# Attention buffers in dead memory, an earlier first FFN slot, and two whole-block tiles in six up groups

### What is the reference?

```python
x = x + jnp.concatenate([o_a, o_b, o_c, o_d], axis=-1) @ w_out
h = rmsnorm(x, norm2_g)
gate, val = jnp.split(causal_dwconv(h @ ffn_w_up, ffn_conv_w), 2, axis=-1)
return x + (jax.nn.silu(gate) * val) @ ffn_w_down     # D_FF = 2816; a last rmsnorm follows
```

### What does the change do?

- The MLA keys and values (`k96`, `mlav`) move from the buffer `spare` into parts of the GDN memory of pair 0; the blocks of pair 1 are laid out in another order, and the three buffers of probabilities are `rows`, `misc` and `rstd`.
- `spare` (16 KB per partition) becomes the slot of the first FFN unit, loaded ahead of unit `U_LATE`; the order of the other FFN slots and what frees them change with it.
- Down parts 0 to 2 come one up group sooner; parts 3 to 5 come after the last up group.
- Two of four tiles are wide in the up groups 0 to 5, instead of one of four in the groups 0 to 7.
- The first up group starts on the first half of the scaled columns, and the scaling is interleaved with the residual addition. The matmuls of the row squares move into that group.
- WEAVE is reordered in its middle: `mk1` earlier, `zm` later, `mlak0`, `y.0` and `out.0` earlier among them.

```diff
--- before.py
+++ after.py
@@ -67,11 +67,11 @@
 WEAVE = """
 m1.0.1 bt gkk.1 lt0 m2.0.1 lt1 uA:4 gkq.1 uA m1.0.2 lt2 gv.1 lt3 krope.0 uB:2 m2.0.2 uB:2 m1.1.0 uB:2
 m1.0.3 uB:2 m1.1.1 z.0 su m2.0.3 m2.1.1 z.1 cq m1.0.4 horner.0 mk0:1 m1.1.2 mk0:2 m2.0.4 mk0:1 m2.1.2 mk0:1
-m1.0.5 mk0:1 m1.1.3 mk0:2 m2.0.5 css m2.1.3 bu.0 yt.0 kvss m1.1.4 bu.1 zm:1 guw.0 zm:1 m2.1.4 zm:1 gpt.0 zm m1.1.5 scan.0 rec.0.0 mk1:2
-m2.1.5 scan.1 rec.0.1 mk1:1 yt.1 scan.2 mk1:1 rec.0.2 mk1:1 cqn.0 guw.1 rec.0.3 mk1:1 rec.0.4 mk1:2 rec.0.5 mlaq gpt.1 y.0 rec.0.6 gelu.0 mlak0 rec.1.0
-mlak1 rec.1.1 kcopy.0 glu.0 glu.1 mlavA gws.0 rec.1.2 mlavB gfin.0 rec.1.3 gout.0 score.0 rec.1.4 gfac.0
-score.1 rec.1.5 gouT.0 score.2 diag.0 rec.1.6 out.2 gws.1 out.3 gfin.1 gout.1 gfac.1
-pt.0 diag.1 score.3 out.0 pt.1 pv.0 gouT.1 diag.2 score.4 out.1 pt.2 pv.1 diag.3 score.5
+m1.0.5 mk0:1 m1.1.3 mk0:2 m2.0.5 css m2.1.3 bu.0 yt.0 kvss m1.1.4 bu.1 mk1:3 m2.1.4 guw.0 mk1:3 m1.1.5 cqn.0 mk1:2 gpt.0 scan.0
+m2.1.5 rec.0.0 zm:2 yt.1 scan.1 rec.0.1 zm scan.2 rec.0.2 guw.1 rec.0.3 mlak0 rec.0.4 y.0 rec.0.5 mlaq gpt.1 rec.0.6 gelu.0 mlak1 gws.0 rec.1.0 glu.0 gfin.0 rec.1.1
+mlavA rec.1.2 glu.1 gout.0 mlavB kcopy.0 rec.1.3 score.0 gfac.0 rec.1.4 score.1 out.2 gouT.0 rec.1.5 score.2
+rec.1.6 diag.0 out.3 gws.1 out.0 gfin.1 gout.1 gfac.1
+pt.0 diag.1 score.3 pt.1 pv.0 gouT.1 diag.2 score.4 out.1 pt.2 pv.1 diag.3 score.5
 pt.3 pv.2 diag.4 score.6 out.4 pt.4 pv.3 diag.5 score.7 out.5
 pt.5 pv.4 diag.6 pt.6 pv.5 diag.7 pt.7 pv.6 out.6 pv.7 out.7
 """
@@ -103,13 +103,14 @@
 U_FFN0 = U_OUT0 + 2
 DPU = 4
 DOWNS = -(-JF // DPU)
-FFN_ORDER = [("up", 0), ("up", 1)]
-for _n in range(DOWNS):
-    FFN_ORDER += [("up", _g) for _g in (2 * _n + 2, 2 * _n + 3) if _g < UPG] + [("down", _n)]
+FFN_ORDER = [("up", 0)]
+for _n in range(3):
+    FFN_ORDER += [("up", 2 * _n + 1), ("up", 2 * _n + 2), ("down", _n)]
+FFN_ORDER += [("up", _g) for _g in range(7, UPG)] + [("down", _n) for _n in range(3, DOWNS)]
 UNITS = U_FFN0 + len(FFN_ORDER)
 WARM = 3
 UPW = 96
-WIDE, WIDE_GROUPS = 1, 8
+WIDE, WIDE_GROUPS = 2, 6
 WUQ, WUKV, WGLU = 2 * D, 3 * D, 3 * D + 512
 
 
@@ -321,14 +322,14 @@
 
         blocks_of, stack_of = [], []
         for p in range(PAIRS):
-            at, b, s = 0, {}, {}
-            for n in ("KN", "LT", "KW", "KD"):
-                b[n] = gdn[p][:, at:at + 2 * L].rearrange("p (c a i) -> p c a i", c=NCH, a=2)
-                at += 2 * L
-            for n in ("QD", "ATT"):
-                b[n] = gdn[p][:, at:at + 2 * QT].rearrange("p (c a i) -> p c a i", c=QC, a=2)
-                at += 2 * QT
-            BLOCKED = at
+            at, b, s = 3 * L * p, {}, {}
+            order = ("KN", "LT", "KW", "KD") + ("QD", "ATT")
+            for n in order[4 * p:] + order[:4 * p]:
+                w = QT if n in ("QD", "ATT") else L
+                b[n] = gdn[p][:, at:at + 2 * w].rearrange("p (c a i) -> p c a i", c=w // CH, a=2)
+                at += 2 * w
+            BLOCKED = 4 * 2 * L + 2 * 2 * QT
+            at %= GDN
             for n in ("DT", "M1", "U"):
                 s[n] = gdn[p][:, at:at + L].rearrange("p (c i) -> p c i", c=NCH)
                 at += L
@@ -358,10 +359,9 @@
         apart = s5buf[:, 2 * ST * WIN:3 * ST * WIN].rearrange("p (f m t) -> p f m t", f=2, m=4)
         rot4 = rotated.rearrange("p r (s t) -> p r s t", s=ST)
 
-        late = spare[:]
-        k96 = late[0:MLA_QK, 0:H * L].rearrange("p (h t) -> p h t", h=H)
-        mlav = late[:, H * L:H * L + D].rearrange("p (b n) -> p b n", b=BLK)
-        prob = [late[0:WIN, H * L + D + L * b:H * L + D + L * b + L] for b in range(PROBS - 1)] + [rows[0:WIN, :]]
+        k96 = gdn[0][0:MLA_QK, 2 * L:2 * L + H * L].rearrange("p (h t) -> p h t", h=H)
+        mlav = gdn[0][:, BLOCKED:BLOCKED + D].rearrange("p (b n) -> p b n", b=BLK)
+        prob = [t[0:WIN, :] for t in (rows, misc, rstd)]
         ropet = utok[:].rearrange("p b n -> p (b n)").rearrange("p (m t) -> p m t", m=2)
         x2T = utok[:].rearrange("p b n -> p (b n)")[:, 0:KD * WIN].rearrange("p (k t) -> p k t", k=KD)
 
@@ -375,8 +375,9 @@
         slots = [[ring[:, r, :]] for r in range(RING)] + [[hT[:].rearrange("p k t -> p (k t)")[:, 0:UNIT]], [rot[:], s5w[:, 0:2 * D]]]
         slots += [[arena[:, UNIT * n:UNIT * n + UNIT]] for n in range(4)] + [[spare[:]]]
         S_FRAME, S_S5, S_GDN, S_S5BUF, S_SPARE = RING, RING + 1, RING + 2, RING + 5, RING + 6
-        FFN_SLOTS = [S_FRAME, S_S5, S_S5BUF, U_LATE % RING, S_GDN, S_GDN + 1, S_GDN + 2, U_OUT0 % RING, S_SPARE,
+        FFN_SLOTS = [S_SPARE, S_FRAME, S_S5, S_S5BUF, U_LATE % RING, S_GDN + 2, U_OUT0 % RING, S_GDN, S_GDN + 1,
                      (U_OUT0 + 1) % RING]
+        LOADS = [*range(1, U_LATE), U_FFN0, *range(U_LATE, U_FFN0), *range(U_FFN0 + 1, UNITS)]
 
         ps = ctx.enter_context(nc.psum_tensor("ps", [P, 8 * L], F32))
 
@@ -548,8 +549,9 @@
 
             if turn[u] > 1:
                 return UNIT_FREE[max(v for v in range(u) if slot_of[v] == slot_of[u])]
-            first = {S_FRAME: [done("mk1")], S_SPARE: [(pv_done, 2 * H)], S_S5: [(y_ps, 1)], S_S5BUF: [(y_ps, 1)]}
-            first.update({S_GDN + n: [(late_dve[p], MIXED) for p in range(1 if n == 0 else PAIRS)] for n in range(3)})
+            first = {S_FRAME: [done("mk1"), done("zm")], S_S5: [(y_ps, 1)], S_S5BUF: [(y_ps, 1)],
+                     S_GDN: [(sc_ps, 2 * H)], S_GDN + 2: [(kv_ps[1], NCH - 1)],
+                     S_GDN + 1: [(late_dve[0], MIXED), (late_dve[1], MIXED), (pv_done, 2 * H)]}
             return first.get(slot_of[u], [])
 
         def head_of(u):
@@ -590,11 +592,11 @@
                 sp.dma_start(slot(0)[:, D * m:D * m + D], a["weights"][0][:, D * m:D * m + D]).then_inc(first_loaded[m], 16)
             sp.dma_start(const[:], a["constants"]).then_inc(s_const, 16)
             sp.dma_start(slot(0)[:, 3 * D:], a["weights"][0][:, 3 * D:]).then_inc(loaded(0)[0], 16)
-            for u in range(1, UNITS):
+            for u in LOADS:
 
                 for s, n in slot_free(u):
                     sp.wait_ge(s, n)
-                if u == U_FFN0 + 1:
+                if u == U_FFN0 + 3:
 
                     sp.wait_ge(*used("mlaq"))
                     sp.dma_start(x2T.rearrange("p k t -> p (k t)"), a["window"]).then_inc(s_win, 16)
@@ -607,7 +609,7 @@
                         sp.dma_start(piece[:, 0:m], a["weights"][u][:, n * i:n * i + m]).then_inc(loaded(u)[0], 16)
                 if u == U_FFN0 + len(FFN_SLOTS):
 
-                    sp.wait_ge(kv_ready, 1)
+                    sp.wait_ge(pT_ps, 2 * H)
                     for hf in range(2):
                         sp.dma_start(gain[OWN * hf:OWN * hf + OWN, :],
                                      a["gain"][:, L * hf:L * hf + L].broadcast_to([OWN, L])).then_inc(s_gain, 16)
@@ -974,26 +976,34 @@
                     ins.then_inc(pv_done, 1)
 
 
-            pe.wait_ge(h2_ready, 2)
+            pe.wait_ge(h2_ready, 1)
             pe.wait_ge(cols_clear, 1)
+
+            def row_squares():
+
+                pe.wait_ge(x2_sq, 1)
+                for k in range(KD):
+                    ins = mm(bank(6, WIN), ones[:], x2_squares[:, k], k == 0, k == KD - 1)
+                ins.then_inc(row_ps, 1)
 
             def up_group(g, u):
                 pe.wait_ge(*loaded(u))
-                if g == 1:
-
-                    pe.wait_ge(x2_sq, 1)
-                    for k in range(KD):
-                        ins = mm(bank(6, WIN), ones[:], x2_squares[:, k], k == 0, k == KD - 1)
-                    ins.then_inc(row_ps, 1)
                 if g >= 2:
                     pe.wait_ge(up_scaled, g - 1)
-                for m in range(4):
-                    for k in range(KD):
-                        w = weights_at(u, L * k + P * m, P)
-                        if m < WIDE and g < WIDE_GROUPS:
-                            ins = mm(bank(4 + g % 2, UPW, UPW * m), w, h2T[:, k], k == 0, k == KD - 1)
-                        else:
-                            ins = strips(bank(4 + g % 2, WIN, UPW * m), w, h2T[:, k, 0:WIN], k == 0, k == KD - 1)
+                halves_of_k = [range(KD // 2), range(KD // 2, KD)] if g == 0 else [range(KD)]
+                for ks in halves_of_k:
+                    if g == 0 and ks[0]:
+                        pe.wait_ge(h2_ready, 2)
+                    for m in range(4):
+                        if m == 2 and ks[0]:
+                            row_squares()
+                        for k in ks:
+                            w = weights_at(u, L * k + P * m, P)
+                            start, stop = k == 0 and (g > 0 or m == 0), k == KD - 1 and (g > 0 or m == 3)
+                            if m < WIDE and g < WIDE_GROUPS:
+                                ins = mm(bank(4 + g % 2, UPW, UPW * m), w, h2T[:, k], start, stop)
+                            else:
+                                ins = strips(bank(4 + g % 2, WIN, UPW * m), w, h2T[:, k, 0:WIN], start, stop)
                 ins.then_inc(up_done, 1)
 
```

(16 more changed lines are left out.)

### What did one profiled run look like?

How to read it: one execution, slowest core, us unless ns; L and a number is a source line. 1 busy time by engine, 2 the same in 40 slices (tenths; PEclk the granted TensorE clock), 3 DMA queues, 4 the chain that set the end, 5 groups by cost and what they waited for, 6 DMA issues and landing times.

```text
span 317.6 us, 8718 instructions; the slowest of 8 cores (313.3 to 317.6 us)
## 1 busy us (share of the span) xinstructions
PE 294.0 (93%) x3860; PEld 211.6 (67%) x3860; DVE 139.7 (44%) x354; ACT 112.3 (35%) x243; POOL 58.0 (18%) x122
## 2 busy tenths in 40 slices
PE   6899999997999999999999998999798798979992
PEld 2234644576788889666895664667797678776760
DVE  1697849740561519524209433444105232222531
ACT  2525762644422030323354277234232111111322
POOL 9320195149301002500312500000000000000000
PEclk9799999999999999999999999799999899997999
DMA  6999524070000043700015079999999999993001
GB/s 105 317 350 363 178 57 208 3 264 0 2 2 0 2 130 140 264 2 2 2 39 230 17 286 316 334 338 338 350 338 340 321 351 336 336 333 123 2 2 33
DMA packets 6404, 56.84 MB, mean 179 GB/s; under 512 B 864, under 2 KB 864, under 8 KB 2912
## 3 DMA queue, kind: packets, MB, share of 16 engines
q1 hardware_dynamic: 6368, 56.30, 52.4%
HBM read 56.03 MB, written 0.26 MB: 177 GB/s over the span
## 4 chain that ended last, share of the span: by engine, by line
PE 75%; ACT 7%; DVE 5%; DMA 5%; issue 4%; SPq 3%; DVEq 0%; ACTq 0%
PE ps L623 71%; DMA const<-constants 5%; PE ps L728 3%; SPq L585 2%; DVE gkv L1323 2%; ACT L1039 1%; ACT arena L1046 1%; PE ps L694 1%; DVE magz L1648 1%; DVE smx L1614 0%; ACT spare L1260 0%; ACT L1245 0%; ACT L1241 0%; ACT L1125 0%; DVE rows L1454 0%
## 5 line engine op out<-in xcount | busy, mean ns | idle before, releaser
L623 PE MATMUL ps<-hT,ring 128*64 128x66 f32 (+2 forms) x432 | 74.7, 349 | 3.3 <-DMA ring<-weights 2.3
L623 PEld LDWEIGHTS ps<-hT,ring 128*64 128x64 f32 (+1 forms) x432 | 34.4, 153 | 32.3 <-issue 21.7
L623 PEld LDWEIGHTS ps<-arena 128*64 128x64 f32 (+1 forms) x828 | 32.9, 142 | 11.8 <-issue 9.0
L623 PE MATMUL ps<-arena 128*64 128x64 f32 (+1 forms) x828 | 37.7, 231 | 0.3 <-ACT arena L1046 0.3
L623 PE MATMUL ps<-ring,hT 128*128 128x256 f32 x128 | 30.2, 385 | 0.0
L623 PEld LDWEIGHTS ps<-ring,hT 128*128 128x128 f32 x128 | 23.6, 190 | 4.9 <-issue 1.7
L1293 ACT ACTIVATE magz<-const,vec 128x64 f32<-128x64 f32 x44 | 11.7, 336 | 42.5 <-DVE const L1642 42.5
L623 PE MATMUL ps<-mok,arena 128*64 128x66 f32 (+1 forms) x592 | 23.3, 227 | 2.5 <-issue 2.5
L623 PEld LDWEIGHTS ps<-mok,arena 128*64 128x64 f32 (+1 forms) x592 | 22.4, 142 | 4.5 <-issue 4.0
L1648 DVE SCALAR_TENSOR_TENSOR magz<-const,vec,magz 128x64 f32<-128x64 f32 x88 | 18.2, 279 | 13.3 <-ACT magz L1293 13.3
L1512 DVE TENSOR_TENSOR arena<-ps,const 128x512 f32<-128x512 f32 x12 | 8.3, 690 | 35.5 <-PE ps L623 35.5
(11 more groups left out here) (298 smaller groups left out, 434.5 us busy)
## 6 DMA issues: line engine op xcount, KB each, us to landing
ring<-weights SPq DMA_DIRECT2D x11, 2048.0 KB, 18.1
arena<-weights SPq DMA_DIRECT2D x7, 2048.0 KB, 20.0
hT<-weights SPq DMA_DIRECT2D x2, 2048.0 KB, 15.1
hT<-frame SPq DMA_DIRECT2D x8, 256.0 KB, 8.2
ring<-weights SPq DMA_DIRECT2D x4, 512.0 KB, 10.0
rot<-weights SPq DMA_DIRECT2D x2, 1024.0 KB, 14.8
s5w<-weights SPq DMA_DIRECT2D x2, 1024.0 KB, 17.1
spare<-weights SPq DMA_DIRECT2D x1, 2048.0 KB, 17.8
```

The lines of the kernel that those rows point to most:

```text
L623: return pe.matmul(out, lhsT, rhs, start=start, stop=stop)
```

### How long did it take before?

| | before |
|---|---|
| median of 3 runs | 318.82 us |
| the profiled execution | 319.52 us |
| span of its slowest core | 317.6 us |
| PE busy | 294.0 us (93%) |
| PEld busy | 211.6 us (67%) |
| DVE busy | 139.7 us (44%) |
| ACT busy | 112.3 us (35%) |
| POOL busy | 58.0 us (18%) |
| HBM read | 56.03 MB |

### What happened to the run time?

New time over old: 0.9902, so faster.

The changed kernel takes 316.18 us (median of 14 runs, 313.58 to 317.10) beside 319.45 us for the kernel before in the same series: a ratio of 0.9902, 95% interval 0.9877 to 0.9927, or 3.3 us less. Ratios leave out the executions in which one die ran slower at a lower clock, so they can differ a little from the quotient of two medians.

What follows compares the result with a forecast made beforehand. From the FFN's start TensorE, not the weights, was taken as the bound, interrupted by gaps of late instructions. Terms 4.1 - 5 - 2 - 1 = -3.9 us gave 314.9 us, range 311 to 320.5.

Steps and rivals of the forecast that it cites:

- The forecast counts nothing for the reordered attention and recurrence steps, as TensorE is busy there before and after: Ahead of the FFN: no gain counted for the reordered steps, since TensorE is busy before and after.
- Wide tiles cost 4.1 us: FFN up groups: a wide tile costs 1.03 us (4.98 against 3.95), so 12 instead of 8 cost +4.1 us.
- The gaps come from weights crowding out instructions, and nearly close: 7 us back: FFN: instructions arrive late behind weights; 5 of 6.75 us of gaps and 2 of 3 us of slow matmuls come back.
- The slot filled ahead ends the stream some 4 us sooner: FFN weight loads: filling a slot ahead ends the queue's saturation some 4 us sooner, helping the gaps nearly close.
- The rival, that the gaps come with the instructions whatever the pace,: FFN: gaps come per instruction block and stay, leaving only 4.1 - 1.0, about 322 us; slower overall was given 0.14.
- The halved start of the first up group, 1.0 us: Start of FFN: beginning on half the scaled columns removes most of the 1.22 us gap before it, -1.0 us.
- The second wide tile as such: FFN up groups: two-wide groups take 6 us, 254 records about 16 us; +4.1 us of tiles against 5 us of gaps.

Runs made afterwards that it cites:

- quiet queue: The kernel before, each FFN unit's load moving an eighth of its bytes, FFN matmuls reading part of a w_out unit, same instructions and waits: 310.62 us, one execution.

### Why the number was right and several of its steps were not

The forecast was 314.9 us, 3.9 less than before; measured were 3.3 less. That the two are so close is luck. The forecast put 2.9 us of gain into the FFN, which is as long as before (80.5 and 80.8 us), and nothing into the reordered steps, which brought 4.1 us: the two misses cancel.

- **The main cause of the outcome.** The FFN starts 4.7 us sooner (229.0 to 224.3, medians of the cores) and stays as long. The new order of the attention and recurrence steps makes 4.1 of those 4.7 us by itself (224.9 us with the order alone). With it go TensorE's pauses of 1.0 and 0.8 us at 191 and 199 us, and a fall of the granted clock to half behind them on six of eight cores. But the order alone made the FFN 3.6 us longer (84.1 us), mainly by gaps in which TensorE's instructions had not arrived. The rest of the change, two wide tiles, the slot filled ahead, the moved down parts and the halved start, takes those back: the gaps fall from 7.6 us with the order alone to 2.9 with both. How much each of these four gives was tested for the first two only.
- **Two halves, one gain.** Neither half of the change is needed for the result. The order alone took 0.9896 of the time before, all but the order 0.9922, both together 0.9902. All but the order gains in the FFN, as forecast (78.0 for 80.5 us); with the new order that gain is gone.
- **What the pauses do.** With two matmuls put into the pauses of the kernel before and nothing else changed, the clock fell on one core instead of six, and the first transposed softmax came 2.5 us sooner (206.0 to 203.5). On two cores of the kernel before the same pauses left the clock up, so they don't bring it down alone. And the FFN started only 0.4 us sooner, the time was the same (1.0008), as gaps of issue of 1.1 us came in. So the pauses account for the clock, but the 4.1 us of the order are not shown to be the clock's alone.
- **The forecast counts nothing for the reordered attention and recurrence steps, as TensorE is busy there before and after.** This is the step that failed. Busy time does not show the clock: on core 3 TensorE was busy in all 13 us from 200 to 213, at a mean clock of 0.74 that rose to 1.00 with the change. The order was worth 4.1 us ahead of the FFN.
- **Wide tiles cost 4.1 us.** Mis-sized: the difference of two durations (4.98 and 3.95) was taken for every tile, while start to start the groups take 3.73, 4.90 and 5.76 us with none, one and two of them. The term is 2.8 us, and FFNs without gaps agree (73.7 us with eight wide tiles, 76.4 with twelve).
- **The gaps come from weights crowding out instructions, and nearly close: 7 us back.** That the stream of weights makes the gaps was right. With an eighth of the FFN's bytes and the same instructions, every gap was gone and the FFN took 73.7 instead of 80.5 us. Gap follows gap in steps of about 127.5 matmul records, and the queue of instructions moves packets of 16 KB, one for about 129 matmul records with their weight loads (an estimate from 30 packets). Here the case can be set beside the Trainium skill: Advanced Engine Details and Errata, section ISA Cache, states cache lines of 16 KB that hold 256 instructions; 127 or 128 matmul records with as many weight loads are about one such line, and the trace agrees. The size was off. The forecast took 6.75 us of gaps from the slowest core, where the mean of the eight is 4.7. Beyond the matmuls' own time the FFN's loss went from 6.8 us (80.5 less 73.7) to 4.4 (80.8 less 76.4), so 2.4 came back, not 7. With the old order put back into the changed kernel the loss was 1.6 (78.0 less 76.4), so 5.2 came back. The forecast held the start of the FFN nearly fixed; starting 4 us sooner under the same stream costs gaps.
- **The slot filled ahead ends the stream some 4 us sooner.** This was right: near 285 instead of 289 us.
- **The rival, that the gaps come with the instructions whatever the pace,** fell. The quiet queue left none of them, and two wide tiles with the slot filled ahead left 2 on average for 4.6. It has this much right: the gaps stand at multiples of about 127.5 records from each other, whatever their number.
- **The halved start of the first up group, 1.0 us.** The pause went from 1.22 to 0.60 us: 0.6.
- **The second wide tile as such.** The forecast had it pay for itself through the gaps. It does not: with one wide tile in eight groups and all else as changed, the kernel took 0.9801 of the time before, against 0.9902. In the profiled execution it costs 2.8 us of matmuls for 1.1 us of gaps, 1.4 us of the FFN. The time differs by more, and that comes from the slowest core (a span of 314.5 against 311.4 us, median over the timed runs); the median cores are 0.7 us apart (310.4 and 309.7). What sets the slowest core apart stays open.

With the slot filled late and all else as changed, the profiled FFN took 2.3 us more and the span of the median core 2.7 (313.1 and 310.4, over the timed runs), but the timed ratio was the same (0.9897). The early fill thus helps the typical core, and the slowest core hides it.

### What carries over to other kernels?

When TensorE's gaps are put down to issue while the DMA queue is full, price a change by two clocks: the work ahead of the stream's end, and the stream's end itself. Work made shorter in that stretch is partly paid back in longer gaps, so parts that each win 1% need not add up. What helped here was to end the stream sooner, by 2.3 us of the FFN; fewer instructions at no more matmul time should help too, but no run tried it. Price the pauses of TensorE also by what the granted clock does behind them, and a matmul shape by start-to-start distances, not by durations. Look at the median core beside the slowest: a part can help the typical core and not show in the time.

### What did the runs show of the hardware?

- Behind two pauses of 1.0 and 0.8 us, at 191 and 199 us in a stretch of small matmuls, the granted clock fell to half for 3 to 7 us on six of eight cores and stayed at 1.00 on two; with the pauses filled with matmuls of ones, it stayed at 1.00 on seven.
- Gaps of issue under a full DMA queue (320 to 350 GB/s) came every 127 or 128 matmul records or a multiple of that; with an eighth of the bytes there was none.
- With the two pauses filled and the clock up, instructions came late soon after: gaps of issue of 1.1 us on average between 200 and 213 us, which had been 0.15.
- On two cores of one die (6 and 7) the changed kernel ran at a third level, 0.81, from 296 us to the end, and a down part took 4.44 instead of 3.60 us. The Trainium skill, TensorE: Matmul & The Clock Gate, section Seeing it yourself, tells of a limit on peak current that takes a whole die to 13/16 (0.81) once three of its cores run dense matmuls. The level agrees with the trace; only two of the four cores showed it here.
